# A feed-forward layer of a hybrid block, in two passes with the products kept in memory

## The edit

The gate and up tiles of all groups come first. SyncE stores each group's f_hi and f_lo into a new scratch in memory, f_cm. A second pass then does the down projection, one half of the tokens (512) after the other: for each of the 32 hidden tiles a unit of 128 x 1024 down weights is multiplied into all eight banks of PSUM, where the sum over the 32 tiles is kept. The down weights are loaded and split once for each half. f comes back in pairs of tiles into f_in, which has eight slots in the place of f_hi and f_lo. VectorE copies the finished sums to tile3 and the adds fall away. The first half's sum of squares is put into the last bank of the second half before that bank's first product.

```diff
+    f_in = sb("f_in", [P, 8, 2, SEQ // 2], f32r, sub_p)
...
+        raw, hi, lo = w_raw[:, q % 2, half * 1024:half * 1024 + 1024], w_hi[:, slot, :], w_lo[:, slot, :]
...
+    F_SLOT = [0, 1, 4, 5, 2, 3, 6, 7]
+    O_DN_PAIR = [[O_DN + i for i in range(4)], [O_DN + 4 + i for i in range(4)]]
...
+        def f_store(g):
+            sp.wait_ge(f_lo_done, 2 * g + 2)
+            for i in range(2):
+                for part, src in enumerate((f_hi, f_lo)):
+                    sp.dma_start(f_cm[:, 2 * g + i, :, part, :].rearrange("h q n -> q h n"), by_two(src[:, g % 2, i, :].bitcast(f32))
+                                 ).then_inc(f_kept[g % 2], 16)
+
+        def f_load(n):
+
+            idx = 2 * n
+            if n >= 4:
+                last = idx - 7
+                if last == FF_T - 1:
+                    b, c = uses(O_DN_PAIR[0][3], 0)
+                    sp.wait_ge(tile_done[b], c + 1)
+                else:
+                    sp.wait_ge(f_used, f_tile_used(last))
+            slot, h, t = F_SLOT[idx % 8], idx // FF_T, idx % FF_T
+            sp.dma_start(f_in[:, slot:slot + 2, :, :].bitcast(f32).rearrange("p a m n -> p a (m n)"),
+                         f_cm[h, t:t + 2].rearrange("a q m n -> q a (m n)")).then_inc(f_pair_in(n)[0], 16)
+
+        def dn_load(g):
+            load_block(sp, w_down_k[g % FFN_GROUPS], Q_DN, g)
+
+        for n in range(4):
+            load_block(sp, (w_gate_k, w_up_k)[n % 2][:, :, 0:256], Q_F0, n)
+        for g in range(1, FFN_GROUPS):
+            gu_load(g)
+            f_store(g - 1)
+        dn_load(0)
+        dn_load(1)
+        for i in range(2):
+            sp.wait_ge(f_kept[i], 64 * (FFN_GROUPS // 2 - i))
+        f_load(0)
+        f_load(1)
+        f_store(FFN_GROUPS - 1)
+        sp.wait_ge(f_kept[1], 64 * (FFN_GROUPS // 2))
+        f_load(2)
+        f_load(3)
         sp.dma_start(res4[:, :, :], p_cm.rearrange("k q t -> q k t")).then_inc(p4_in, 16)
...
+        for g in range(2, 2 * FFN_GROUPS):
+            dn_load(g)
+            if g + 2 < 2 * FFN_GROUPS:
+                f_load(g + 2)
+            for i in x1_at.get(g, ()):
+                x1_load(i // 4, i % 4)
...
+        def down(h, t, js):
+
+            idx = FF_T * h + t
+            u, slot = U_DN + idx, F_SLOT[idx % 8]
+            fh, fl = f_in[:, slot, 0, :], f_in[:, slot, 1, :]
+            for j in js:
+                o = O_DN_PAIR[h][j // 2]
+                b = uses(o, 0)[0]
+                if t == 0 and j % 2 == 0:
+                    wait_buffer(pe, o)
+                dst, c = ps[:, 2 * b + j % 2, :], slice(j * P, j * P + P)
+                first = nc.tensor.matmul(dst, w_hi[:, u % 2, c], fh, start=(t == 0), stop=False)
+                if j == 0:
+                    first.then_inc(unit_begun, 1)
+                nc.tensor.matmul(dst, w_hi[:, u % 2, c], fl, start=False, stop=False)
+                last = nc.tensor.matmul(dst, w_lo[:, u % 2, c], fh, start=False, stop=(t == FF_T - 1))
...
+        for h in range(2):
+            for t in range(FF_T):
+                pe.wait_ge(split_done, 2 * (U_DN + FF_T * h + t) + 2)
+                if t % 2 == 0:
+                    pe.wait_ge(*f_pair_in((FF_T * h + t) // 2))
+                if h and t == 0:
+                    down(h, t, range(7))
+                    b = uses(O_DN_PAIR[1][3], 0)[0]
+                    pe_sum(pe, ps[:, 2 * b + 1, :], "n3", 0).then_inc(late_sum, 1)
+                    pe.wait_ge(late_ln, 3)
+                    down(h, t, range(7, 8))
+                else:
+                    down(h, t, range(8))
...
-        def dn(it, g, u, q, o):
-            for j in range(8):
-                b = wait_tile(dve, o, j, it, PO)
-                if it is None and g == 0:
-                    dve.wait_ge(x1_kept, 32)
-                    v.tensor_copy(tile3[:, j, :], buf(b)).then_inc(tile_free[b], 1)
-                else:
-                    v.tensor_tensor(tile3[:, j, :], buf(b), tile3[:, j, :], ALU.add).then_inc(tile_free[b], 1)
...
+        def dn_copy(h, m):
+            b = wait_tile(dve, O_DN_PAIR[h][m])
+            v.tensor_copy(pair_of(tile3, h, m), by_two(buf(b))).then_inc(tile_free[b], 1)
```

More of the change, by code:

```diff
@@ L52, in hybrid_block_kernel @@
     y_cm = scratch("y_cm", [16, P, SEQ])
+    f_cm = scratch("f_cm", [2, D_FF // P, P, 2, SEQ // 2])
     gdn_in = scratch("gdn_in", [NCH, 3, P, 2 * SEQ])
@@ L109, in hybrid_block_kernel @@
     sub = ExitStack()
+    sub_p = ExitStack()
+    f_in = sb("f_in", [P, 8, 2, SEQ // 2], f32r, sub_p)
+    sub_p.close()
     pj = sb("pj", [P, KD, SEQ], f32, sub)
@@ L222, in hybrid_block_kernel @@
     hv_done = sem("hv_done")
-    x_in = [sem(f"x_in{i}") for i in range(4)]
+    row_in = [sem(f"row_in{i}") for i in range(4)]
     grow_in, d_in = sem("grow_in"), sem("d_in")
@@ L285, in branch_weights @@
         return weights_k((w_br_ssm, w_br_gdn)[which])[:, :, n * 256:(n + 1) * 256]
-    y_in, mg_in, res_in, res4_in, out_kept = (
-        [sem(f"{n}{i}") for i in range(2)] for n in ("y_in", "mg_in", "res_in", "res4_in", "out_kept"))
+    y_in, mg_in, res4_in, out_kept, f_kept = (
+        [sem(f"{n}{i}") for i in range(2)] for n in ("y_in", "mg_in", "res4_in", "out_kept", "f_kept"))
+    res_in, f_used = sem("res_in"), sem("f_used")
     p4_in, x1_kept = sem("p4_in"), sem("x1_kept")
@@ L412, in split_unit @@
             pool.wait_ge(raw_in[q % 2], count if it is None else it * (4 * per) + count)
[L413 to L416, removed]
+        if k:
+            w = 2048 // k
+            raw = w_raw[:, q % 2, :].rearrange("p (k n) -> p k n", k=k)[:, :, half * (w // 2):(half + 1) * (w // 2)]
+            hi = w_hi[:, slot, :].rearrange("p (k n) -> p k n", k=k)
+            lo = w_lo[:, slot, :].rearrange("p (k n) -> p k n", k=k)
+        else:
+            raw, hi, lo = w_raw[:, q % 2, half * 1024:half * 1024 + 1024], w_hi[:, slot, :], w_lo[:, slot, :]
         if it is None:
@@ L1369, in hybrid_block_kernel @@
     FFN_ITERS = (FFN_GROUPS - 2) // 2
[L1370 to L1376, removed]
+    GU_U, GU_Q, GU_O = 4, 2, 4
+    U_LOOP, Q_LOOP, O_LOOP = U_F1 + GU_U, Q_F1 + GU_Q, O_F1 + GU_O
+    PU, PQ, PO = 2 * GU_U, 2 * GU_Q, 2 * GU_O
+    U_DN, Q_DN, O_DN = U_LOOP + FFN_ITERS * PU, Q_LOOP + FFN_ITERS * PQ, O_LOOP + FFN_ITERS * PO
+    FF_T = D_FF // P
+    F_SLOT = [0, 1, 4, 5, 2, 3, 6, 7]
+    O_DN_PAIR = [[O_DN + i for i in range(4)], [O_DN + 4 + i for i in range(4)]]
+    U_PP, Q_PP, O_PP = U_DN + 2 * FF_T, Q_DN + FF_T, O_DN + 8
     O_PP_TILE = [O_PP + i for i in (0, 1, 3, 4, 5, 6, 7, 8)]
-    O_N3 = [O_LAST + 6, O_PP + 2]
+    O_N3 = O_PP + 2
     U_PG, Q_PG, O_PG = U_PP + 2, Q_PP + 1, O_PP + 9
@@ L1417, in adds_before, with ffn_steps, f_tile_used, f_pair_in @@
         return ADDED.index((name, h, 3)) + 1
-    def ffn_steps(eng, first, gate_up, down):
+    def ffn_steps(eng, first, gate_up):
         first()
         gate_up(None, 1, U_F1, Q_F1, O_F1)
-        down(None, 0, U_F1 + GU_U, Q_F1 + GU_Q, O_F1 + GU_O)
         with eng.Fori(0, FFN_ITERS) as it:
             for i in range(2):
-                u, q, o = U_LOOP + i * PU // 2, Q_LOOP + i * PQ // 2, O_LOOP + i * PO // 2
-                gate_up(it, 2 + i, u, q, o)
-                down(it, 1 + i, u + GU_U, q + GU_Q, o + GU_O)
+                gate_up(it, 2 + i, U_LOOP + i * GU_U, Q_LOOP + i * GU_Q, O_LOOP + i * GU_O)
+    def f_tile_used(idx):
+        return idx + 1 if idx < FF_T else idx
+    def f_pair_in(n):
+        return row_in[n % 4], 32 + 16 * (n // 4 + 1)
     wo_blocks = [weights_k(w_out)[:, :, n * 256:(n + 1) * 256] for n in range(4)]
@@ L1466, in sp_tail, with gu_load @@
         sp.wait_ge(xt_kept, 48)
-        sp.dma_start(res3[:, :, :], x_cm.rearrange("k q t -> q k t")).then_inc(res_in[0], 16)
+        sp.dma_start(res3[:, :, :], x_cm.rearrange("k q t -> q k t")).then_inc(res_in, 16)
         while blocks[0] < len(branch_blocks):
             next_block()
[L1471 to L1476, removed]
+        def gu_load(g):
+            q = Q_F1 if g == 1 else Q_LOOP + (g - 2) * GU_Q
@@ L1477, in gu_load @@
             for i, w in enumerate((w_gate_k, w_up_k)):
[L1478 to L1486, removed]
+                load_block(sp, w[:, :, 256 * g:256 * g + 256], q, i)
@@ L1487, in sp_tail @@
+        f_load(2)
+        f_load(3)
         sp.dma_start(res4[:, :, :], p_cm.rearrange("k q t -> q k t")).then_inc(p4_in, 16)
-        dn_load(None, FFN_GROUPS - 1, U_LAST, Q_LAST, O_LAST)
-        load_block(sp, w_pp_k, Q_PP, 0)
-        load_block(sp, w_pg_k[:, :, 0:256], Q_PG, 0)
         def x1_load(h, m):
@@ L1500, in x1_load @@
                          ).then_inc(res4_in[i % 2], 16)
[L1502 to L1506, removed]
+        x1_at = {12: (0, 1), FFN_GROUPS + 3: (2,), FFN_GROUPS + 4: (3,), FFN_GROUPS + 5: (4,), FFN_GROUPS + 6: (5,)}
+        for g in range(2, 2 * FFN_GROUPS):
[4 more added lines that the diff above has]
+                x1_load(i // 4, i % 4)
+        load_block(sp, w_pp_k, Q_PP, 0)
```

(91 more changed lines are left out.)

## The computation

```python
h = rms_norm(x, g_ffn_pre[i])
act = jax.nn.gelu(causal_dwconv(h @ w_ffn_gate[i], conv_ffn_w[i]) + conv_ffn_b[i], approximate=True)
f = (act * (h @ w_ffn_up[i])) @ w_ffn_down[i]
x = x + rms_norm(f, g_ffn_post[i])
e = jax.nn.sigmoid(x @ w_ple_gate[i]) * (p[i].astype(x.dtype) @ w_ple_proj[i])
x = x + rms_norm(e, g_ple_post[i])
```

## Baseline

| what | us |
|---|---|
| time, median of 3 runs | 2752.76 (2752.13 to 2754.75) |
| the profiled execution's own time | 2752.25 |
| its span in the profile | 2750.2 |
| TensorE matmuls busy | 2589.1 (94%) |
| VectorE busy | 1453.9 (53%) |
| ScalarE busy | 537.4 (20%) |
| GpSimd busy | 1051.0 (38%) |
| data moved | 304.06 MB, 111 GB/s on average, 271 GB/s in the busiest slice |
| mean granted TensorE clock | 0.975 of full speed |

### Profiler output for the unedited kernel

How to read it: one execution, slowest core, us unless ns; L and a number is a source line. 1 busy time by engine, 2 the same in 40 slices (tenths; PEclk the granted TensorE clock), 3 DMA queues, 4 the chain that set the end, 5 groups by cost and what they waited for, 6 DMA issues and landing times. The chain is left out here.

```text
span 2750.2 us, 29475 instructions
## 1 busy us (share of the span) xinstructions
PE 2589.1 (94%) x12016; PEld 2120.2 (77%) x12016; DVE 1453.9 (53%) x1183; ACT 537.4 (20%) x544; POOL 1051.0 (38%) x549
## 2 busy tenths in 40 slices
PE   6999999899989998989998799999999999999995
PEld 5888888577778887768876588888888888888774
DVE  4779776224665655642425744444444444444755
ACT  4100101455413223230013200000000000000432
POOL 2333332454535435513354433333333333333361
PEclk8999999899999999999998999999999999999997
DMA  5322222688675655543243211111111111111231
GB/s 196 107 92 84 99 98 91 188 271 263 239 213 154 186 167 153 154 158 130 92 153 107 92 46 46 46 46 46 46 52 55 46 46 46 46 46 61 92 107 61
DMA packets 276942, 304.06 MB, mean 111 GB/s; under 512 B 43821, under 2 KB 241786, under 8 KB 272762
## 3 DMA queue, kind: packets, MB, share of 16 engines
q1 hardware_dynamic: 246122, 248.88, 29.3%
q10 hardware_dynamic: 30736, 54.01, 5.4%
HBM read 216.35 MB, written 86.51 MB: 110 GB/s over the span
## 5 line engine op out<-in xcount | busy, mean ns | idle before, releaser
L438 PE MATMUL ps<-act_hi,w_hi 128*128 128x512 f32 x2288 | 918.5, 401 | 26.0 <-ACT ring_b L888 14.0
L442 PE MATMUL ps<-act_hi,w_lo 128*128 128x512 f32 x2288 | 901.3, 394 | 0.0
L441 PE MATMUL ps<-act_lo,w_hi 128*128 128x512 f32 x2288 | 894.8, 391 | 0.0
L423 POOL TENSOR_SCALAR w_hi<-w_raw 128x1024 fp32r<-128x1024 f32 x219 | 253.0, 1155 | 1419.4 <-PE ps L438 604.9
L425 POOL TENSOR_TENSOR w_lo<-w_raw,w_hi 128x1024 fp32r<-128x1024 f32 x219 | 576.0, 2630 | 18.3
L438 PEld LDWEIGHTS ps<-act_hi,w_hi 128*128 128x128 f32 x2288 | 432.5, 189 | 121.2 <-ACT ring_b L888 16.0
L442 PEld LDWEIGHTS ps<-act_hi,w_lo 128*128 128x128 f32 x2288 | 431.7, 189 | 99.2
L441 PEld LDWEIGHTS ps<-act_lo,w_hi 128*128 128x128 f32 x2288 | 432.2, 189 | 96.3 <-issue 4.1
L2013 DVE TENSOR_TENSOR tile<-ps,tile 128x1024 f32<-128x1024 f32 x112 | 135.7, 1221 | 107.9 <-PE ps L1577 106.5
L2452 DVE SCALAR_TENSOR_TENSOR ring_a<-xin,par,ring_a 128x1024 f32<-128x1024 f32 x108 | 185.1, 1714 | 11.8 <-DVE ring_a L2446 0.3
L1573 PE MATMUL ps<-f_hi,w_hi 128*128 128x512 f32 x480 | 189.1, 394 | 0.0
(11 more groups left out here) (288 smaller groups left out, 2904.1 us busy)
## 6 DMA issues: line engine op xcount, KB each, us to landing
w_raw<-in_w_in_dram SPq DMA_DIRECT2D x34, 1024.0 KB, 5.3
spill<-ring_b ACTq DMA_DIRECT2D x67, 512.0 KB, 2.6
w_raw<-in_w_ffn_gate_dram SPq DMA_DIRECT2D x17, 1024.0 KB, 5.4
w_raw<-in_w_ffn_up_dram SPq DMA_DIRECT2D x17, 1024.0 KB, 5.4
w_raw<-in_w_ffn_down_dram SPq DMA_DIRECT2D x16, 1024.0 KB, 4.9
qkv_a<-spill SPq DMA_DIRECT2D x8, 1536.0 KB, 6.9
dec_a<-cum_rows SPq DMA_DIRECT2D x16, 512.0 KB, 12.4
gdn_in<-hrow SPq DMA_DIRECT2D x8, 1024.0 KB, 14.0
```

The lines of the kernel that those rows point to most:

```text
L423: nc.gpsimd.tensor_scalar(hi, raw, 1.0, 0.0, ALU.mult, ALU.add).then_inc(split_done, 1)
L438: first = nc.tensor.matmul(o, wh, mov[0][:, k, c], start=(k == 0), stop=False)
L441: nc.tensor.matmul(o, wh, mov[1][:, k, c], start=False, stop=False)
L442: last = nc.tensor.matmul(o, wl, mov[0][:, k, c], start=False, stop=(k == KD - 1))
```

## Forecast, written ahead of the run

The prediction took TensorE to bound the feed-forward, so that only its pauses can change the time. Its terms summed as 9 + 1 + 1 - 2.5 = +8.5 us, to 2761 us, range 2753 to 2768.

## Timing with the edit

Slower: a run takes 0.52% more time than it did.

| | before | after |
|---|---|---|
| median of 20 runs, us | 2753.16 | 2768.91 |
| ratio of after to before | | 1.0052 (95%: 1.0039 to 1.0064) |
| the profiled execution's own time, us | 2752.25 | 2769.18 |
| its span in the profile, us | 2750.2 | 2767.4 |
| VectorE busy, us | 1453.9 | 1325.4 |

The kernel became slower by 0.52% by this ratio, which is 14.3 us of 2753.16 (the two medians themselves lie 15.8 us apart). One of the 20 executions after (9841.86 us at a mean granted clock of 0.512) is left out of the ratio.

The account below looks back on a forecast made before the run.

Parts of the forecast that it names:

- TensorE bounds the feed-forward, and only its pauses count: Feed-forward: TensorE busy all 200.00 us from 2200 to 2400; matmuls keep number and shapes, VectorE's lost adds are off the path.
- A pause of 9 us at the fifth of the 32 hidden tiles: Where the passes meet: fifth step's weights ready at T + 31, TensorE there at T + 22, so it waits about 9 us.
- The bytes ahead in the queue decide: Third weight block's queue, theory tested by reordering loads: each MB ahead is worth about 2.7 us of pause.
- 1 us for the clock behind the pause: Behind the pause where the passes meet: 1 us more may go to a lower clock, as 0.94 in 2650 to 2700.
- 1 us for the sum of squares between the halves: Between the two token halves of the second pass: the sum of squares costs about 1 us.
- The 2.65 us of idle time in the tail fall away: In 2600 to 2650: 2.65 us of idle TensorE gained, since the first half's normalization is then over.
- the rest of the tail: Tail apart from the idle time gained in 2600 to 2650: forecast as unchanged.

## Looking back

### Why the prediction was right in direction, and what it mis-sized

The main cause of the measured outcome is that the third block of down weights lands too late where the two passes meet. TensorE stood still for 7.9 us waiting for its split, and restarted slowly, which cost another 1.5 us. With that block alone issued earlier in the queue, and nothing else changed, the ratio to the kernel before fell from 1.0052 (1.0039 to 1.0064) to 1.0008 (0.9995 to 1.0021). By these ratios that is about 12 us, each known to some 3.5 us, where the one trace has 9.6 us for the pause and its restart.

- *TensorE bounds the feed-forward, and only its pauses count.* Right inside the passes, but for the slower pace below. In the first pass TensorE was busy 200.00 of 200 us with 875 matmuls. VectorE lost 128 us of busy time (1453.9 to 1325.4), and the time did not fall. Twice the down weights to split (GpSimd 1051.0 to 1164.8 us) and 84 MB more to move hardly showed either: with the pause gone the kernel is within about 0.2% of before. At the sum between the halves VectorE was on the path, as told below.
- *A pause of 9 us at the fifth of the 32 hidden tiles, by this chain: f_lo ready, its store, four loads of 1 MB, the split.* Right in mechanism. The pause was 8.1 us from start to start, but the nearness is partly luck, as two errors nearly cancel. From the start of the last product (2234.58), f_lo ended 5.7 us later as forecast. The store was complete at 12.7 us, not 10.6: it is four transfers, whose issue alone took 3.1 us, and not one of 4.9. The block was there at about 25.5, not 27: the first load took 5.0 us as forecast, but each further MB 2.6 us and not 3.9, as loads queued together move faster than the 271 GB/s of the busiest slice before (411 GB/s in the 8 us before TensorE restarts). The split weights were ready at 29.7, forecast 31.
- *The bytes ahead in the queue decide.* Shown: with 2 MB ahead of the block TensorE waited 4.46 us, with 3 MB 7.94, with 4 MB 9.56. The four loads landed in the order of their issue, and the block, issued only 1.4 us behind the first, landed 12.7 us behind that first issue. "On each SDMA engine descriptors are consumed in ring order", says the Trainium skill (DMA: Bandwidth & Descriptors, Queues, rings and completion order). The trace agrees, with landings about 2.6 us apart. What the prediction didn't ask is whether the block had to stand there. Its half of w_raw was free at 2239.20, before f_lo was even complete. That it was behind the loads is only the order of the program.
- *1 us for the clock behind the pause.* It was 1.5 us: the matmuls started 0.59 us apart, then five times 0.43 and once 0.33, while the granted clock of 2264 to 2268 was 0.60. The forecast went by a pause of 8.8 us in a window of the kernel before; that pause ran on past the window's end and lasted 9.09 us.
- *1 us for the sum of squares between the halves.* This is the term of the forecast that was mis-sized most, and it was given without a row. The sum waited 2.0 us for the last add of VectorE, and the bank it had filled was free again only 0.8 us after it; from start to start, without the sum's own time, it cost 3.3 us, where the same sum cost 0.5 us in the kernel before. The wait came from an add that ran beside a split on GpSimd: it took 3.44 us, where it took 1.22 us in the kernel before with GpSimd idle. The change put this split there, as the second half needs the down weights anew. In the runs with the block issued right behind the store and with the block ahead of the p load, the granted clock of the matmuls behind the sum was 0.50, and the sum cost 6.2 to 6.4 us.
- *The 2.65 us of idle time in the tail fall away.* Right: the wait of 2.6 us for split weights in the gate projection is gone, and the tail is 2.4 us shorter. But the second half's sum waited 1.5 us where it waited 0.5 before, so that the rest of the tail was not quite unchanged. And the first half's normalization now runs beside the second half's splits: one w_hi took 2.64 us instead of 1.05, and TensorE waited 0.4 and 0.3 us for late splits, from start to start 1.3 us.
- *Not foreseen: a slower pace.* From the restart at 2264 to the next pause at 2427, matmuls started every 0.2333 us instead of 0.2289 at a granted clock of 1.00. That cost 3.0 us (684 starts of 0.0044). It is not shown to come from the change: after pauses of 4.46 us and 9.56 us at the same place, in the runs with another order of loads, it did not come, and in the run with the block early it lay in the first pass. What starts it is open, and so is its share of the 14.3 us in an average execution.

The sum: 8.1 + 1.5 + 3.0 + 3.3 and 1.3 for the late splits make 17.2 us. Less the 0.5 us of the same sum in the kernel before this is 16.7, against 16.65 more in the feed-forward; 2.4 us less behind it leave 14.2. The forecast was +8.5 us and the outcome +14.3, near the upper end of the forecast range (2767.1 from 2752.76, and a median of 2768.9, where the range ended at 2768). In this trace the difference is above all the slower pace (3.0), the sum between the halves (1.8 us more, net of the kernel before) and the late splits (1.3).

### What to carry to other kernels

Where two stages meet, list the loads of the first steps in the order of their deadlines and compare it with the order in the queue. A wait for a store holds every load behind it in that program, also those that don't need the store. A load without a near deadline (here the p load) goes behind those that have one. And where one engine is busy without a gap, work taken from another engine need not show: here 128 us less on VectorE was worth nothing. Count the new places at which the busy engine can run dry, also those where an engine with time to spare is held up beside another.

### What the runs showed of the hardware

The same matmul, 128x512 on float32 data, started every 0.2289 us or every 0.2333 us at the same granted clock of 1.00. The slower pace held without a break for 163 us in one execution (2264 to 2427 us) and for about 720 us in another (1563 to 2285 us). Both times it began behind some matmuls at the lower clock (starts 0.43 us apart) and ended at a wait of TensorE; in two other executions the lower clock at the same place was followed by the faster pace. Over a whole first pass (859 matmuls in 200 us instead of 875) the slower pace costs some 14 us. That is of the size of the effect that this study was about, so a single execution is a poor judge of 0.5%. The cause is open.

An add or subtraction of VectorE with no input from PSUM, begun beside a w_lo split of GpSimd, took 3.4 us instead of 1.22 and ended 1.09 us behind the end of the split, in both kernels. An engine that is busy less than half of the time can thus still be late.
